# The order of latent rows and context rows over an expert's weight blocks

## The edit

In layer 0 the gate and up products run as latent 0, latent 1, context 0, context 1 (before: latent 0, context 0, context 1, latent 1), and the down products as context 0, context 1, latent 0, latent 1 (before: latent 0, context 0, context 1, latent 1). The releases of the blocks move to the last reader of each. ScalarE and VectorE take the latent hidden rows ahead of the context ones. For layer 1 the order of the products is the same as before.

```diff
@@ expert_blocks
-            let_go += [("blocks_used", n)] * 2 + [("gu_lat", e + 1)] * 2
+            let_go += [("blocks_used", n)] * 2 + [("gu_done", e + 1)] * 2
@@ let_go
+            if name == "gu_done":
+                return S["gu_ctx" if l < DEPTH - 1 else "gu_lat"], l * NE + k if l == DEPTH - 1 else k
@@ ScalarE, hidden(e)
+                    act.wait_ge(S["gu_lat"], n0 + e + 1)
+                    if e:
+                        act.wait_ge(S["hid_lat"], n0 + e)
+                    act.activation(sg_l, ps[0][:, 0:512], ACT.Silu).then_inc(S["silu_lat"], 1)
                     if ctx_on:
                         act.wait_ge(S["gu_ctx"], n0 + e + 1)
                         ...
-                    act.wait_ge(S["gu_lat"], n0 + e + 1)
-                    ...
@@ VectorE
+                    dve.wait_ge(S["silu_lat"], n0 + e + 1)
+                    TT(hid_l, sg_l, ps[0][:, 512:1024], ALU.mult).then_inc(S["hid_lat"], 1)
                     if ctx_on:
                         dve.wait_ge(S["silu_ctx"], n0 + e + 1)
                         TT(hid_c[64:P, :], sg_c[64:P, :], ps[1][64:P, 0:512], ALU.mult).then_inc(S["hid_ctx"], 1)
-                    dve.wait_ge(S["silu_lat"], n0 + e + 1)
-                    TT(hid_l, sg_l, ps[0][:, 512:1024], ALU.mult).then_inc(S["hid_lat"], 1)
@@ TensorE, gate_up(e, n)
-                    gate, up = block(n), block(n + 1)
-                    lat(0, gate, 0)
-                    ins = lat(0, up, 512)
+                    first = [block(n), block(n + 1)]
+                    lat(0, first[0], 0)
+                    ins = lat(0, first[1], 512)
+                    if not ctx_on:
+                        ins.then_inc(S["blocks_used"], 1)
                     if e == 0:
                         rows_turned(1)
+                    second = [block(n + 2), block(n + 3)]
+                    lat(1, second[0], 0)
+                    lat(1, second[1], 512).then_inc(S["gu_lat"], 1)
                     if ctx_on:
                         pe.wait_ge(S["rows_mod"], n0 + e + 1)
-                        ins = ctx_rows(0, gate, up)
-                    ins.then_inc(S["blocks_used"], 1)
-                    gate, up = block(n + 2), block(n + 3)
-                    if ctx_on:
-                        ctx_rows(1, gate, up).then_inc(S["gu_ctx"], 1)
-                    lat(1, gate, 0)
-                    lat(1, up, 512).then_inc(S["gu_lat"], 1)
+                        ctx_rows(0, *first).then_inc(S["blocks_used"], 1)
+                        ctx_rows(1, *second).then_inc(S["gu_ctx"], 1)
@@ TensorE, down(e, n)
-                    w = block(n)
-                    ins = lat(0, w)
+                    first, second = block(n), None
                     if ctx_on:
-                        ins = ctx_rows(0, w)
-                    ins.then_inc(S["blocks_used"], 1)
-                    w = block(n + 1)
-                    if ctx_on:
-                        ctx_rows(1, w).then_inc(S["down_ctx"], 1)
-                    lat(1, w).then_inc(S["down_lat"], 1)
+                        ctx_rows(0, first)
+                        second = block(n + 1)
+                        ctx_rows(1, second).then_inc(S["down_ctx"], 1)
+                    lat(0, first).then_inc(S["blocks_used"], 1)
+                    if second is None:
+                        second = block(n + 1)
+                    lat(1, second).then_inc(S["down_lat"], 1)
```

More of the change, by code:

```diff
@@ L320, in expert_blocks @@
     return order, let_go
-LET_GO_COUNT = {"blocks_used": 2 * NE, "gu_lat": NE, "down_lat": NE}
+LET_GO_COUNT = {"blocks_used": 2 * NE, "down_lat": NE}
 def expert_turns(l, b):
@@ L1237, in hidden @@
                         act.activation(sg_c[64:P, :], ps[1][0:64, 0:512], ACT.Silu).then_inc(S["silu_ctx"], 1)
-                    act.wait_ge(S["gu_lat"], n0 + e + 1)
-                    if e:
-                        act.wait_ge(S["hid_lat"], n0 + e)
-                    act.activation(sg_l, ps[0][:, 0:512], ACT.Silu).then_inc(S["silu_lat"], 1)
                 def weighted(e):
```

## What the kernel has to compute

```python
def expert_choice_ffn(h, router_w, router_b, w_gate, w_up, w_down):
    ...
    cap = EC_CAPACITY * n // N_EXPERTS
    gates, idx = lax.top_k(jnp.swapaxes(affinity, 1, 2), cap)
    xg = jax.vmap(lambda hb, ib: hb[ib])(h, idx)
    hid = jax.nn.silu(jnp.einsum('becd,edf->becf', xg, w_gate)) * jnp.einsum('becd,edf->becf', xg, w_up)
    y = jnp.einsum('becf,efd->becd', hid, w_down) * gates[..., None].astype(h.dtype)
    ...
def reference(...):
    for l in range(DEPTH):
        ctx_out = l < DEPTH - 1
        ...
        f_l = expert_choice_ffn(modulate(rmsnorm(x, ...), ...), router_w[l], ..., w_down[l])
        if ctx_out:
            f_c = expert_choice_ffn(modulate(rmsnorm(ctx, ...), ...), router_w[l], ..., w_down[l])
```

## Where the time went without the edit

| what | value |
|---|---|
| median of 3 runs | 2196.61 us (2194.42 to 2198.47) |
| profiled execution, its own time | 2195.54 us |
| profiled execution, span | 2193.7 us |
| TensorE (PE) busy in the span | 1906.6 us, 87% |
| PE busy, 700 to 880 us (experts, layer 0) | 180.00 of 180 us, granted clock 1.00 |
| data moved there | 397 GB/s, DMA share 1.03 |
| PE busy, 1800 to 2000 us (experts, layer 1) | 154.59 of 200 us, granted clock 0.89 |
| data moved there | 402 GB/s, DMA share 1.03 |

### One profiled run, no edit

How to read it: one execution, slowest core, us unless ns; L and a number is a source line. 1 busy time by engine, 2 the same in 40 slices (tenths; PEclk the granted TensorE clock), 3 DMA queues, 4 the chain that set the end, 5 groups by cost and what they waited for, 6 DMA issues and landing times. The chain is left out here.

```text
span 2193.7 us, 25051 instructions
## 1 busy us (share of the span) xinstructions
PE 1906.6 (87%) x10554; PEld 915.5 (42%) x10554; DVE 627.2 (29%) x1168; ACT 504.4 (23%) x999; POOL 209.2 (10%) x225
## 2 busy tenths in 40 slices
PE   4998999979869999999996999999694978777775
PEld 2655565534423333333333766655341323222221
DVE  2257552362331111111105356523523100000002
ACT  3146541452200000000005145524221000000002
POOL 2300000110010111111101000001100100000000
PEclk9999999999879999999998999999796999888988
DMA  9520304112379999999999123014209999999997
GB/s 340 173 77 1 135 1 160 71 39 77 114 267 383 393 401 393 394 401 394 394 389 321 39 77 135 1 66 165 77 29 355 400 403 404 401 401 404 401 400 268
DMA packets 166368, 534.50 MB, mean 244 GB/s; under 512 B 10600, under 2 KB 19122, under 8 KB 166258
## 3 DMA queue, kind: packets, MB, share of 16 engines
q1 hardware_dynamic: 148112, 487.39, 57.1%
q0 software_dynamic: 16480, 40.21, 6.6%
q10 hardware_dynamic: 1666, 5.31, 0.6%
HBM read 507.72 MB, written 25.17 MB: 243 GB/s over the span
## 5 line engine op out<-in xcount | busy, mean ns | idle before, releaser
L2590 PE MATMUL ps<-ring,arena 128*64 128x512 f32 x1056 | 254.2, 635 | 47.1 <-DMA ring<-in_w_up 33.7
L2590 PE MATMUL ps<-arena 128*64 128x512 f32 x892 | 214.0, 629 | 30.8 <-DMA arena<-in_w_up 30.8
L1989 PE MATMUL ps<-arena,ring 128*128 128x256 f32 (+1 forms) x640 | 201.2, 476 | 9.6 <-DMA ring<-in_w_in 6.7
L2590 PEld LDWEIGHTS ps<-ring,arena 128*64 128x64 f32 x1056 | 81.7, 146 | 207.6 <-issue 204.0
L1989 PEld LDWEIGHTS ps<-arena,ring 128*128 128x128 f32 x640 | 122.6, 193 | 89.0 <-issue 69.6
L1908 DVE TENSOR_TENSOR arena<-arena,ps 128x512 f32<-128x512 f32 x32 | 22.0, 688 | 443.8 <-ACT arena L1241 443.8
L2498 PE MATMUL ps<-ring,arena 128*128 128x512 f32 x320 | 141.0, 594 | 0.4 <-DVE arena L1782 0.4
L2590 PEld LDWEIGHTS ps<-arena 128*64 128x64 f32 x892 | 69.8, 145 | 164.9 <-issue 164.9
L742 POOL DMA_INDIRECT expert_sums<-arena,small x32 | 51.6, 1613 | 857.1 <-ACT arena L1248 827.3
L2647 PE MATMUL ps<-ring,arena 128*64 128x512 f32 x544 | 122.6, 594 | 1.0 <-ACT arena L1255 0.7
L1241 ACT ACTIVATE arena<-ps 128x512 f32<-128x512 f32 x32 | 19.1, 597 | 439.2 <-PE ps L2590 439.2
(11 more groups left out here) (329 smaller groups left out, 2395.9 us busy)
## 6 DMA issues: line engine op xcount, KB each, us to landing
ring<-in_w_gate SPq DMA_DIRECT2D x35, 2048.0 KB, 21.5
ring<-in_w_down SPq DMA_DIRECT2D x34, 2048.0 KB, 22.4
ring<-in_w_up SPq DMA_DIRECT2D x31, 2048.0 KB, 15.8
arena<-in_w_down SPq DMA_DIRECT2D x25, 2048.0 KB, 23.7
ring<-in_ada_w SPq DMA_DIRECT2D x24, 2048.0 KB, 11.9
arena<-in_w_gate SPq DMA_DIRECT2D x24, 2048.0 KB, 21.0
arena<-in_w_up SPq DMA_DIRECT2D x23, 2048.0 KB, 15.3
ring<-in_w_in SPq DMA_DIRECT2D x6, 2048.0 KB, 13.0
```

Source lines behind the costliest of these rows:

```text
L1989: ins = mm(o[0:n, c0:c1], w[:, k, col:col + n], hT[:, k, c0:c1], start=k == 0, stop=k == KD - 1)
L2590: ins = mm(ps[0][hf * 64:hf * 64 + 64, col:col + 512], xl[e % 2][:, at:at + CAP_L], w[c][:, hf * 512:hf * 512 + 512], start=b + c == 0, st ...
```

## Measured

Change in run time: +0.38%.

| | before | changed |
|---|---|---|
| median | 2195.31 us (10 runs, 2192.69 to 2202.39) | 2203.82 us (10 runs, 2199.04 to 2209.86) |
| ratio | | 1.0038, 95% interval 1.0025 to 1.0051 |
| span of the profiled execution | 2193.7 us | 2208.0 us |

A forecast was written before the change was run, and what follows sets the result against it. Weight transfers, at 34 us per expert against TensorE's 33.3, were taken to bound layer 0's experts. The last expert 5.4 us late, less about 1 of saved switches, plus up to 1 for a late landing: 5 us; forecast 2201.6, range 2196.5 to 2207.

The forecast's parts named there:

- The direction and the time: Whole kernel: slower by over 0.2% at chance 0.56, within 0.2% at 0.37, faster at 0.07; 2201.6 us.
- The transfers start 7 us later and stay so: Layer 0's experts: first gate and up blocks released about 7 us later, so the weight stream starts and ends 7 us later.
- 34 for an expert's blocks: Layer 0's weight transfers: 5.7 us per block, 34 us per expert, slower than TensorE's 33.3 us.
- TensorE waits, and the experts end 5 us later: Layer 0's last expert: the second latent pass waits for its up block, 5.4 us late; 5 us after corrections.
- the landing of the last second up block: End of layer 0's weight stream: lands near 1129.9 us, where it was 1122.9 before.
- The switches of width: TensorE, layer 0: one switch of operand width saved in nearly every expert, 0.5 to 0.6 us each, 8 to 9 over 16.
- the saving would be waited away: Layer 0's experts: switches saved before the last wait bring nothing; only about 1 us saved behind it counts.
- the other outcome that I named: Whole kernel: about 2189 us if the transfers have room to catch up; faster by over 0.2% had chance 0.07.
- Nothing behind the experts: After layer 0's experts: no further loss was counted; the experts' 5 us stood for the whole kernel.

The follow-up runs named there:

- second trace of the changed kernel: The changed kernel run once more with nothing altered, for another profile: 2204.63 us, ratio 1.0041 (1.0026 to 1.0057) to the kernel before.
- second traces of both kernels: The changed kernel and the kernel before, each run once more unaltered: 2204.63 us and 2196.07 us, ratios 1.0041 and 1.0005.

## Looking back

### Why the prediction was right, and which sizes were off

**The main cause.** The change lets the first two weight blocks of each expert go 7 us later, and the transfers never win that back: they need 33.6 us for an expert's blocks, and TensorE 33.0 to 33.3 us for an expert's products. With the old order of the products and only this release moved, the kernel took 2203.7 us, 1.0035 (1.0018 to 1.0052) of the kernel before, against 1.0038 for the whole change. With context rows at both ends of the gate and up products, so that the release and the first use of the second pair of blocks stood where they had been and one switch of width was still saved, TensorE never waited for weights, and layer 0's experts took 533.5 us, less than the 535.7 before; with the change they take 540.6 to 541.4.

**The direction and the time.** The forecast was slower, 2201.6 us, within 2196.5 to 2207; measured were 2203.8. The kernel before ran at 2195.3 beside it, so 5.0 us were forecast and 8.5 measured. The range was wide enough to hold a loss behind the experts for which the sum had no term.

**The transfers start 7 us later and stay so: right.** Counted from the experts' first product, the first request behind the filled buffers came at 20.8 us, before at 13.1. Late in the experts (1000 to 1140 us) the transfers run at 395 GB/s, before at 396. In the second trace of the changed kernel the waits for up blocks in the later experts stand 33.4 to 33.8 us apart, 33.6 in the mean, where I had put 34 for an expert's blocks. What I had not said is that it is no matter of the first expert alone: when only that one let go as early as before, the transfers ran dry one expert later, and the kernel took 2203.7 us all the same.

**TensorE waits, and the experts end 5 us later: right.** I put the landing of the last second up block 503.9 us after the first product (1129.9 less 626.05); it came at 504.5. So the last second latent pass began 6.0 us later than at the old pace, where I had 5.4, and 0.3 us of it came back behind that wait, where I had about 1: the experts took 5.7 us longer in that trace. In the second traces of both kernels they took 4.8 us longer. Two things add up there. The late release alone makes them 2.7 us longer. The rest fits the earlier need: the second pair of blocks is now wanted 7 us after an expert's start, not 10.5, so that less of the delay is hidden; no run moved this need alone.

**The switches of width: the size was wrong.** I took 0.5 to 0.6 us for each expert, 8 to 9 in all, from the idle time in front of a weight load (0.81 us against 0.29). With half of each down block left out, the transfers had room, and an expert took 32.99 us, before 33.28: 0.29 us for two switches, 4.6 in 16 experts. Weight loads overlap the products, and their idle time is not idle time of the products: in the changed kernel 32 records take 6.92 us ahead of others of the same width (1093.43 to 1100.35) and 7.01 ahead of the switch (1100.35 to 1107.36). The Trainium skill, in "TensorEngine Tiling (Array Packing)", Key Properties, says that a change of the tiling mode drains TensorE; this case's trace agrees that a switch between 64 and 32 columns costs something, 0.15 us. The step hardly changed the sum, as I had said that the saving would be waited away. But the other outcome that I named, 2189 us if the transfers had room, was not there either: 4.6 us off would have been 2192, and with that room made the kernel took 2194.8 us, beside 2195.9 for the kernel before.

**Nothing behind the experts: this step failed.** I let the 5 us of the experts stand for the whole. Behind them, up to layer 1's first expert, 2.1 us more are lost in the second traces (5.2 in the first). The last scatter, issued by GpSimd, must land before its sums can be read back, and layer 1's first weights, which follow the late experts' weights in SyncE's queue, are still on the way then: the last one asked for by then lands 9.7 us after the last product of the experts in the second trace (issued at 1163.30, 13.1 us to landing), before 6.9 (1156.46 and 12.1). The sums are asked for 10.4 us after that product, before 8.8. With half of each down block left out it was 8.6 us, so it is the queue of weights that delays them. The Trainium skill, in "DMA: Bandwidth & Descriptors", Rules for kernel authors, says that transfers issued by SyncE, ScalarE and GpSimd run on the same 16 DMA engines and interleave; this case's trace agrees, as the sums come 1.6 us later behind the later weights. It also fits that context rows at both ends gained nothing in the total, 2197.75 us: 2.2 us were won in the experts, and the sums were asked for 11.1 us after them, 2.3 later than before.

**What stays open.** 4.8 and 2.1 us and smaller differences make the 7.6 us between the second traces; the medians differ by 8.5 (5.5 to 11.2 by the interval of the ratio). In the first traced execution of the changed kernel, 2209.86 us, 3.1 us more arose ahead of the experts, where no instruction is changed, at a granted clock of 0.83 between 460 and 500 us against 0.96; a second trace did not show it. Why some executions of the changed kernel lie at 2206 to 2210 us, and why the part between the two layers' experts was 3.4 us longer with half of each down block left out, though the sums were not late, no run told. With the late release alone that part was 3.9 us longer, of which the late sums account for 2.4.

### What to carry to other kernels

Where weights pass through a ring of buffers, the moment at which a buffer is let go is as much a part of the schedule as the products: before moving work past the last reader of a block, look at how much faster than the engine the transfers are, for that is what can make up for the delay; here they were not faster. An order that keeps the first release early and still groups products of one width, such as one kind of rows at each end, avoids the wait, though here it gained nothing in the total (1.0008). Price a switch by the starts of the matmuls on both sides, not by the idle time of the weight loads.

### What the runs showed of the hardware

Waits of 2.26 us in the first trace and of 1.98 us with the first expert released early were followed by the same 8.78; a wait of 1.77 us in the second trace was followed by 7.09.

A wait in the profile runs from the modelled end of a matmul, 0.17 us after the point at which the next one starts in an unbroken run (7.09 against 6.92). In that second trace six waits for up blocks add up to 5.8 us. With 6 x 0.17 and 1.7 that makes 8.5 of the 8.8 us by which layer 0's experts took longer than with half of each down block left out.
